# Key panels one after the other over all token blocks, with a warm-up of TensorE, in a decoder layer on eight cores

## The chip, the cores and the metric

The kernel runs on the 8 cores of one Trainium2 chip. Each core computes 64 of the 512 token rows of the output; what it needs of the other rows (keys, values) it computes itself, so there is no exchange between cores. The metric is the device time in microseconds of the slowest core.

## What is computed

The reference is one layer with three branches (a gated short convolution, sparse attention over the tokens that an indexer chooses, attention into 256 memory tokens), merged, and then a feed-forward part with a convolution. The change touches the start, where the keys of all 512 tokens are made:

```python
xn = rmsnorm(x, g_mix)
proj = xn @ w_in                       # columns for b, c, h, q, k, v, indexer, ...
k = rmsnorm(k.reshape(B, T, N_HEADS, HEAD_DIM), k_norm_g)
...
score = einsum('qh,qhs->qs', wi, relu(einsum('qhd,sd->qhs', qi, ki)))
_, sel = lax.top_k(score, k_sel)       # then softmax attention over k[sel], v[sel]
...
x = x + merged @ w_o
x = x + (silu(gate) * val) @ w_down
```

## The kernel before

`plan()` writes out one list of steps, and each engine (TensorE = `pe`, ScalarE = `act`, VectorE = `dve`, GpSimd = `pool`) walks that same list in order and does its own part of each step. So a step's place in the list is its place in the queue of every engine that takes part in it. SyncE (`sp`) issues the transfers in an order of its own. Waits are on semaphores.

Weights come in panels of up to 128 x 2048 f32 (1 MB). A `("split", p)` step has ACT write the high part of panel p (`whi`, L839) and `("split low", p)` has DVE write the low part (`wlo`, L1040), in two pieces each; panel 0 has steps of its own (`"split first"`, L829 and L1031), in quarters. A product is then three matmuls for each of its 8 slices of the contraction: high x high, high x low, low x high (L1181 to L1183). `("features", g)` does the same splitting for the token matrix in feature-major form: groups 0 and 1 are the two halves of token block 0, group 2 is block 1, group 3 is blocks 2 and 3, group 4 the core's own 68 rows (`xo`), each with ACT writing `xn_hi` or `xo_hi` (L807) and DVE the low part (L992).

The keys have two panels, ("k", 0) and ("k", 1), of 256 columns each, and four token blocks of 128. `product("product", ("k", half, b // 2), b % 2)` is block b with panel `half`: 24 matmuls of 256 columns. Two blocks share a PSUM bank. When a bank is full, ACT takes Squares of it (`sq`, L696, which waits for the norms of its two blocks), DVE reduces them (L903, L905), GpSimd takes the power (L661, L666), DVE normalises the bank in the step `"chain norm"` (`qn`, L1053), TensorE transposes it (`"turn"`, L1200) and ACT copies it to `kT` (L753). `chain(key)` puts the chain norm two products later and the turn four products later (five for the last bank). `("norm", i)` has ACT square and sum token block i (L795) as soon as its tokens have landed, DVE take the mean (L980) and GpSimd the power (L640); i = 4 (`TB`) is the core's own rows, tensor `x_rows`.

After the keys come the two halves of the indexer's query (`"qi"`), `"copy factors"` (DVE, L1000), `"key factors"` (TensorE multiplies them with the identity, L1388), the indexer's key (`"ki"`), the queries, and then `("idx", h)` (L1402), whose scores feed the top-k rounds.

The function `panel_columns` and the places of the panels in SBUF aren't changed. `load_panel(p)` makes SyncE wait until the panel that had the place before has its low part; panel 4 takes the place of panel 0, panel 5 that of panel 1.

Of the kernel before, what the change touches and what calls it, by code (L numbers as in the profile page):

```python
# [24 lines left out]
P = 128  # L25
# [9 lines left out]
TB = T // P  # L35
# [11 lines left out]
N_RAW, N_SPLIT = 4, 4  # L47
# [12 lines left out]
KI_AT = IH * ID - QI_COLS  # L60
LAG = 4
HL_A = 12
DOWN = [(k, 2) for k in range(0, FT - 2, 2)] + [(FT - 2, 1), (FT - 1, 1)]
N_COLUMNS = 3 * 2 * FT + 40

# [6 lines left out]
def plan():  # L72
# [11 lines left out]
    def add(*s):  # L84
        steps.extend(s)
# [5 lines left out]
    def product(*s):  # L91
        add(s)
        for entry in agenda:
            entry[0] -= 1
        for entry in [e for e in agenda if e[0] <= 0]:
            add(entry[1])
            agenda.remove(entry)

    def chain(key):
        later(2, ("chain norm", key))  # L100
        later(5 if key == ("k", 1, TB // 2 - 1) else 3 if key[0] == "km" else 4, ("turn", key))
# [1 line left out]
    indexer = [("idx", h) for h in range(IH)]  # L103
    rounds = [("topk", r) for r in range(TOPK // 8)]
    add(("consts",), ("features", 0), ("split first", 0), ("split first", 1), ("features", 1))
    add(*(("split first", q) for q in range(2, 4)), ("split", 1), ("split low", 1), ("features", 2),
        ("features", 3))
    for p, (kind, i) in enumerate(panels):
        if kind == "k":

            for b in range(TB) if i == 0 else ():
                for half in range(2):
                    if (b, half) == (1, 0):
                        add(("norm", 0), ("norm", 1))
                    if (b, half) == (2, 0):
                        add(("norm", 2), ("norm", 3), ("split", 2), ("split low", 2))
                    if (b, half) == (2, 1):
                        add(("features", 4), ("norm", TB))
                    if (b, half) == (TB - 1, 0):
                        add(("split", 3), ("split low", 3))  # L120
                    if (b, half) == (TB - 1, 1):
                        add(("split", N_SPLIT), ("split low", N_SPLIT))
                    product("product", ("k", half, b // 2), b % 2)
                    if b % 2 == 1:
                        chain(("k", half, b // 2))
            continue
        if (kind, i) == ("wo", 3):
            add(("turn", ("x2", 0)))
# [100 lines left out]
def hybrid_layer(nc, x, x_features, x_rows, row_features, row_pos, mem, mem_features, columns, panel_weights, out):  # L229
# [100 lines left out]
    with ExitStack() as ctx:  # L330
# [16 lines left out]
        ident = sb("ident", [P, P])  # L347
# [67 lines left out]
        t_bank, s_bank, o_bank = bank[3:5], bank[5:7], bank[O_BANK]  # L415
# [132 lines left out]
        def _(sp):  # L548
# [34 lines left out]
            def load_features(g, at):  # L583
                sp.dma_start(x_feat[:, at], x_features[:, at]).then_inc(feat_landed[g], 16)

            half = KD // 2
            load_features(0, slice(0, half * P))
            first = raw[0][:, :].rearrange("p (k n) -> p k n", k=KD)
            sp.dma_start(first[:, 0:half, :], source[0][:, 0:half, :]).then_inc(first_landed, 16)
            load_features(1, slice(half * P, KD * P))  # L590
            sp.dma_start(first[:, half:KD, :], source[0][:, half:KD, :]).then_inc(raw_landed[0], 16)
            load_panel(1)
            load_features(2, slice(KD * P, KD * 2 * P))
            load_features(3, slice(KD * 2 * P, KD * T))
            for i in range(3):
                load_tokens(i)
            load_panel(2)
# [580 lines left out]
        def _(pe):  # L1178
            def product(o, a, b, start, stop):

                pe.matmul(o, a[0], b[0], start=start, stop=False)  # L1181
                pe.matmul(o, a[1], b[0], start=False, stop=False)  # L1182
                return pe.matmul(o, a[0], b[1], start=False, stop=stop)  # L1183
# [194 lines left out]
                last.then_inc(turn_ready, 1)  # L1378

            pe.wait_ge(pool_const, 2)  # L1380
            for step in steps:
                kind = step[0]
                if kind == "key factors":
# [3 lines left out]
                    for b in range(TB):  # L1387
                        last = pe.matmul(tb[0:ID + IH, b * P:(b + 1) * P], factors[:, b, :], ident[:, :], start=True,  # L1388
                                         stop=True)
# [13 lines left out]
                elif kind == "score":  # L1403
# [5 lines left out]
                    if unit == "m":  # L1409
                        for i in range(2):  # L1410
                            last = pe.matmul(ps[0:R, i * M:(i + 1) * M], qmT[:, h + i, :], kmT[:, h + i, :], start=True,
                                             stop=True)
# [115 lines left out]
```

## Time and profile before

| | |
|---|---|
| time, median of 3 runs | 324.46 us (323.65 to 326.41) |
| profiled execution, span of the slowest core (core 7) | 325.2 us |
| spans of the eight cores | 317.5 to 325.2 us |
| PE, DVE, ACT busy on core 7 | 293.9, 262.9, 193.0 us |
| moved by DMA on core 7 | 85.3 MB, mean 262 GB/s |

For the profiled execution the page has the span, from the first to the last instruction; its time as a run is one of the same kind as the three timed ones and isn't listed apart. All times in the rows are microseconds from the start of a core's span. Granted clock 1.00 is TensorE at 2.4 GHz, 0.50 at 1.2 GHz.

### The profile page before, as it was taken

The page shows a single profiled execution, that of the slowest core. Times are in us where ns is not written, and L with a number is a line of the kernel's source. Part 1 is how long each engine was busy: PE and PEld are TensorE (multiplying, and loading weights), DVE is VectorE, ACT ScalarE, POOL GpSimd, SP SyncE. Part 2 cuts the span into 40 slices and gives each one's busy share as a digit, 9 for nine tenths or more (in the row PEclk, how much of TensorE's full clock was granted, in tenths as well). Part 3 has the DMA queues.
Part 4 walks back from the last instruction along what each step waited for, and adds up shares of the span by engine and source line. Part 5 has one row for each costly group of instructions (what it writes and reads, how often), then busy time and mean ns, then how long its engine had stood idle before and what let it go on. Part 6 is the DMA issues. An engine that isn't in the chain of part 4 may idle for free.

```text
span 325.2 us, 5266 instructions; the slowest of 8 cores (317.5 to 325.2 us)
## 1 busy us (share of the span) xinstructions
PE 293.9 (90%) x1970; PEld 231.8 (71%) x1970; DVE 262.9 (81%) x475; ACT 193.0 (59%) x322; POOL 28.9 (9%) x38
## 2 busy tenths in 40 slices
PE   0459999899999989999999999889999999999944
PEld 0459995699848985355566755557999899999822
DVE  0555697986599999898987889994378999999984
ACT  0667896972385247476589687644255466667621
POOL 2001664060010110000000000000000000000001
PEclk9969999999999999999999999999699999999995
DMA  6999999880159923999598999999968999999401
GB/s 110 255 286 336 308 347 327 286 303 2 25 192 289 317 84 124 332 329 337 199 363 269 301 322 340 320 319 353 340 243 312 313 327 321 344 344 338 196 2 33
DMA packets 13273, 85.30 MB, mean 262 GB/s; under 512 B 1532, under 2 KB 1660, under 8 KB 3904
## 3 DMA queue, kind: packets, MB, share of 16 engines
q1 hardware_dynamic: 12760, 83.83, 78.0%
q0 software_dynamic: 272, 1.05, 1.0%
q8 instruction: 16, 0.26, 0.3%
q10 hardware_dynamic: 216, 0.09, 0.2%
q14 instruction: 9, 0.07, 0.1%
HBM read 84.70 MB, written 0.26 MB: 261 GB/s over the span
## 4 chain that ended last, share of the span: by engine, by line
PE 40%; DVE 38%; DMA 8%; issue 5%; ACT 4%; SPq 4%; ACTq 0%; DVEq 0%
DVE wlo L1040 20%; PE bank L1181 10%; PE bank L1183 9%; PE bank L1182 9%; DMA x<-x_rows 8%; DVE taps L1145 3%; DVE conv L1154 3%; PE bank L1415 2%; ACT whi L839 2%; PE bank L1221 2%; PE bank L1200 2%; DVE work L1082 2%; PE bank L1436 2%; DVE taps L1140 1%; PE bank L1228 1%
## 5 line engine op out<-in xcount | busy, mean ns | idle before, releaser
L1040 DVE TENSOR_TENSOR wlo<-raw,whi 128x1024 fp32r<-128x1024 f32 (+2 forms) x119 | 136.6, 1189 | 19.6 <-ACT whi L839 19.1
L839 ACT ACTIVATE whi<-raw 128x1024 fp32r<-128x1024 f32 (+2 forms) x120 | 116.4, 1022 | 8.6 <-DMA raw<-panel 5.0
L1228 PE MATMUL bank<-x_t,raw 128*128 128x66 f32 x352 | 55.2, 255 | 1.2 <-DVE x_t L967 0.6
L1228 PEld LDWEIGHTS bank<-x_t,raw 128*128 128x128 f32 x352 | 52.4, 194 | 1.7 <-issue 0.8
L1181 PE MATMUL bank<-whi,xn_hi 128*128 128x256 f32 x128 | 38.1, 297 | 16.0 <-DVE wlo L1031 12.4
L1181 PEld LDWEIGHTS bank<-whi,xn_hi 128*128 128x128 f32 x128 | 25.9, 202 | 16.5 <-issue 12.4
L1182 PE MATMUL bank<-whi,xn_lo 128*128 128x256 f32 x128 | 37.6, 293 | 0.0
L1183 PE MATMUL bank<-wlo,xn_hi 128*128 128x256 f32 x128 | 37.5, 293 | 0.0
L1181 PE MATMUL bank<-whi,xo_hi 128*68 128x512 f32 (+2 forms) x96 | 36.1, 380 | 0.0
L1182 PE MATMUL bank<-whi,xo_lo 128*68 128x512 f32 (+2 forms) x96 | 34.9, 367 | 0.0
L1183 PE MATMUL bank<-wlo,xo_hi 128*68 128x512 f32 (+2 forms) x96 | 34.9, 366 | 0.0
L1182 PEld LDWEIGHTS bank<-whi,xn_lo 128*128 128x128 f32 x128 | 25.9, 203 | 0.2
L1183 PEld LDWEIGHTS bank<-wlo,xn_hi 128*128 128x128 f32 x128 | 25.8, 202 | 0.0
L1246 PE MATMUL bank<-whi,xo_lo 128*66 128x256 f32 x80 | 25.0, 312 | 0.0
L1242 PE MATMUL bank<-whi,xo_hi 128*66 128x256 f32 x80 | 25.0, 312 | 0.0
L1247 PE MATMUL bank<-wlo,xo_hi 128*66 128x256 f32 x80 | 22.6, 282 | 0.0
L661 POOL TENSOR_TENSOR c_stats<-c_stats,m_half 128x8 f32<-128x8 f32 (+3 forms) x8 | 16.4, 2051 | 56.1 <-DVE c_stats L905 56.1
L1181 PEld LDWEIGHTS bank<-whi,xo_hi 128*68 128x68 f32 (+1 forms) x96 | 14.0, 146 | 10.3 <-issue 3.2
L824 ACT ACTIVATE silu<-conv 128x128 f32<-128x128 f32 x11 | 3.4, 311 | 27.9 <-DVE conv L1154 27.9
L1183 PEld LDWEIGHTS bank<-wlo,xo_hi 128*68 128x68 f32 (+1 forms) x96 | 13.9, 145 | 6.7
L1181 PE MATMUL bank<-whi,memn_hi 128*128 128x256 f32 x64 | 18.6, 291 | 0.0
L1182 PE MATMUL bank<-whi,memn_lo 128*128 128x256 f32 x64 | 18.0, 281 | 0.0
(210 smaller groups left out, 549.1 us busy)
## 6 DMA issues: line engine op xcount, KB each, us to landing
raw<-panel SPq DMA_DIRECT2D x71, 1024.0 KB, 9.9
raw<-panel SPq DMA_DIRECT2D x4, 512.0 KB, 13.0
x_tok<-x SPq DMA_DIRECT2D x4, 512.0 KB, 18.5
raw<-panel SPq DMA_DIRECT2D x2, 592.0 KB, 21.4
x_feat<-x_features SPq DMA_DIRECT2D x1, 1024.0 KB, 16.6
mem_feat<-mem_features SPq DMA_DIRECT2D x1, 1024.0 KB, 18.9
mem_tok<-mem POOLq DMA_DIRECT2D x1, 1024.0 KB, 11.1
x_feat<-x_features SPq DMA_DIRECT2D x2, 256.0 KB, 8.4
```

Of the source, the lines that this page charges most:

```text
L661: pool.tensor_tensor(st[:, 16:16 + n], st[:, 8:8 + n], m_half[0:rows, 0:n], ALU.pow).then_inc(c_pow, 1)
L839: act.activation(whi[split_at[p] % N_SPLIT][:, sl], raw[place[p]][:, sl], ACT.Copy)\
L1040: dve.tensor_tensor(wlo[at][:, sl], raw[place[p]][:, sl], whi[at][:, sl], ALU.subtract)\
L1145: dve.scalar_tensor_tensor(taps[:, at], up_t[:, i * UPR + 1:i * UPR + 1 + OWN], col(tap_f(1, (i // 2) * FT + 2 * j + i % 2)), taps[:, at], ...
L1154: dve.scalar_tensor_tensor(conv[:, j % 2, at], up_t[:, i * UPR + 2:i * UPR + 2 + OWN], col(tap_f(2, (i // 2) * FT + 2 * j + i % 2)), taps[ ...
L1181: pe.matmul(o, a[0], b[0], start=start, stop=False)
L1182: pe.matmul(o, a[1], b[0], start=False, stop=False)
L1183: return pe.matmul(o, a[0], b[1], start=False, stop=stop)
L1228: return pe.matmul(ps[:, c * UPR:(c + 1) * UPR], w[:, k, c * P:(c + 1) * P], x2_t[:, k, :], start=start, stop=stop)
L1242: pe.matmul(tb[0:UPR, 0:COLS], x2_hi[:, k, :], w[0][:, k, :], start=k == 0, stop=False)
L1246: pe.matmul(tb[0:UPR, 0:COLS], x2_lo[:, k, :], w[0][:, k, :], start=False, stop=False)
L1247: last = pe.matmul(tb[0:UPR, 0:COLS], x2_hi[:, k, :], w[1][:, k, :], start=False, stop=k == KD - 1)
```

## The change

Three things change. The key products go panel by panel: blocks 0 to 3 with panel 0, then blocks 0 to 3 with panel 1, with the norms, splits and features placed anew between them; features 2 and 3 stand before the split of panel 1. SyncE issues features 2 and 3 before panel 1. And before its first step TensorE multiplies the 128 x 128 identity with itself 30 times, into a bank that the first transposes use later.

```diff
--- before.py
+++ after.py
@@ -60,6 +60,7 @@
 KI_AT = IH * ID - QI_COLS
 LAG = 4
 HL_A = 12
+WARM = 30
 DOWN = [(k, 2) for k in range(0, FT - 2, 2)] + [(FT - 2, 1), (FT - 1, 1)]
 N_COLUMNS = 3 * 2 * FT + 40
 
@@ -103,26 +104,26 @@
     indexer = [("idx", h) for h in range(IH)]
     rounds = [("topk", r) for r in range(TOPK // 8)]
     add(("consts",), ("features", 0), ("split first", 0), ("split first", 1), ("features", 1))
-    add(*(("split first", q) for q in range(2, 4)), ("split", 1), ("split low", 1), ("features", 2),
-        ("features", 3))
+    add(*(("split first", q) for q in range(2, 4)), ("features", 2), ("features", 3), ("split", 1), ("split low", 1))
     for p, (kind, i) in enumerate(panels):
         if kind == "k":
 
-            for b in range(TB) if i == 0 else ():
-                for half in range(2):
-                    if (b, half) == (1, 0):
-                        add(("norm", 0), ("norm", 1))
-                    if (b, half) == (2, 0):
-                        add(("norm", 2), ("norm", 3), ("split", 2), ("split low", 2))
-                    if (b, half) == (2, 1):
-                        add(("features", 4), ("norm", TB))
-                    if (b, half) == (TB - 1, 0):
-                        add(("split", 3), ("split low", 3))
-                    if (b, half) == (TB - 1, 1):
-                        add(("split", N_SPLIT), ("split low", N_SPLIT))
-                    product("product", ("k", half, b // 2), b % 2)
-                    if b % 2 == 1:
-                        chain(("k", half, b // 2))
+            for b in range(TB):
+                if (i, b) == (0, 1):
+                    add(("norm", 0), ("norm", 1))
+                if (i, b) == (0, 2):
+                    add(("norm", 2), ("split", 2), ("split low", 2))
+                if (i, b) == (0, 3):
+                    add(("norm", 3))
+                if (i, b) == (1, 0):
+                    add(("features", 4), ("norm", TB))
+                if (i, b) == (1, 1):
+                    add(("split", 3), ("split low", 3))
+                if (i, b) == (1, 3):
+                    add(("split", N_SPLIT), ("split low", N_SPLIT))
+                product("product", ("k", i, b // 2), b % 2)
+                if b % 2 == 1:
+                    chain(("k", i, b // 2))
             continue
         if (kind, i) == ("wo", 3):
             add(("turn", ("x2", 0)))
@@ -589,9 +590,9 @@
             sp.dma_start(first[:, 0:half, :], source[0][:, 0:half, :]).then_inc(first_landed, 16)
             load_features(1, slice(half * P, KD * P))
             sp.dma_start(first[:, half:KD, :], source[0][:, half:KD, :]).then_inc(raw_landed[0], 16)
-            load_panel(1)
             load_features(2, slice(KD * P, KD * 2 * P))
             load_features(3, slice(KD * 2 * P, KD * T))
+            load_panel(1)
             for i in range(3):
                 load_tokens(i)
             load_panel(2)
@@ -1378,6 +1379,8 @@
                 last.then_inc(turn_ready, 1)
 
             pe.wait_ge(pool_const, 2)
+            for _ in range(WARM):
+                pe.matmul(t_bank[1][:, 0:P], ident[:, :], ident[:, :], start=True, stop=True)
             for step in steps:
                 kind = step[0]
                 if kind == "key factors":
```

With it the list begins so: features 0, split first 0 and 1, features 1, split first 2 and 3, features 2, features 3, split 1; product (k,0) block 0; norm 0, norm 1; block 1; norm 2, split 2; block 2; norm 3; block 3; chain norm of bank (k,0,0); features 4, norm 4; product (k,1) block 0; split 3; block 1; turn (k,0,0), chain norm (k,0,1); block 2; split 4; block 3; turn (k,0,1), chain norm (k,1,0), copy factors, split 5; qi; split 6; qi; turn (k,1,0), chain norm (k,1,1), key factors, ki. Before, it was: features 0, split first 0 and 1, features 1, split first 2 and 3, split 1, features 2, features 3; the products of block 0; norm 0, norm 1; those of block 1; norm 2, norm 3, split 2; (k,0) block 2; chain norm (k,0,0), features 4, norm 4; (k,1) block 2; chain norm (k,1,0), split 3; (k,0) block 3; turn (k,0,0), split 4; (k,1) block 3; turn (k,1,0), copy factors, split 5; qi; chain norm (k,0,1), split 6; qi; chain norm (k,1,1), key factors, ki, turn (k,0,1).

## Rows read from the trace of the kernel before

**Rows 1.** Spans and mean granted clocks of three cores.

```profile
core 1: 317.5 us, clock 0.994
...
core 3: 322.1 us, clock 0.980
...
core 7: 325.2 us, clock 0.964
```

**Rows 2.** Timeline, core 7, PE: start, duration, instruction, idle and releaser.

```profile
12.40 0.55 PE L1181 MATMUL bank<-whi,xn_hi 128*128 128x256 f32 x1 [12.40 <-DVE wlo L1031]
...
20.39 0.58 PE L1181 MATMUL bank<-whi,xn_hi 128*128 128x256 f32 x1 [3.62 <-DVE wlo L1040]
...
25.62 0.28 PE L1181 MATMUL bank<-whi,xn_hi 128*128 128x256 f32 x1
...
28.47 0.28 PE L1181 MATMUL bank<-whi,xn_hi 128*128 128x256 f32 x1
...
43.48 0.31 PE L1181 MATMUL bank<-whi,xo_hi 128*68 128x148 f32 x1
...
46.85 0.23 PE L1183 MATMUL bank<-wlo,xo_hi 128*68 128x148 f32 x1
...
47.29 1.07 PE L1388 MATMUL bank<-ident,factors 128*40 128x128 f32 x8 [0.21 <-DVE factors L1000]
...
48.28 0.43 PE L1181 MATMUL bank<-xn_hi,whi 128*40 128x512 f32 x1
...
62.27 0.48 PE L1402 MATMUL bank<-k_stack,q_stack 96*68 96x512 f32 x1
```

**Rows 3.** Timeline, core 7, ACT, 18 to 45 us.

```profile
18.02 2.00 ACT L839 ACTIVATE whi<-raw 128x1024 fp32r<-128x1024 f32 x2 [3.38 <-DMA raw<-panel]
...
23.91 3.31 ACT L807 ACTIVATE xn_hi<-x_feat,cst 128x256 fp32r<-128x256 f32 x8 [1.11 <-DMA x_feat<-x_features]
...
30.22 0.84 ACT L696 ACTIVATE sq<-bank,n_stats 128x256 f32<-128x256 f32 x2 [0.92 <-POOL n_stats L640]
...
39.33 1.06 ACT L795 ACTIVATE rl<-x 68x1024 f32<-68x1024 f32 x1 [1.20 <-DMA x<-x_rows]
...
40.38 1.27 ACT L839 ACTIVATE whi<-raw 128x592 fp32r<-128x592 f32 x2
...
42.84 2.00 ACT L839 ACTIVATE whi<-raw 128x1024 fp32r<-128x1024 f32 x2
...
44.74 0.82 ACT L696 ACTIVATE sq<-bank,n_stats 128x256 f32<-128x256 f32 x2
```

**Rows 4.** Timeline, core 7, DVE, 37 to 47 us.

```profile
37.02 0.68 DVE L1053 TENSOR_TENSOR qn<-bank,c_stats 128x512 f32<-128x512 f32 x1
...
37.62 1.68 DVE L992 SCALAR_TENSOR_TENSOR xo_lo<-row_feat,cst,xo_hi 128x68 fp32r<-128x68 f32 x8
...
42.55 0.68 DVE L903 TENSOR_REDUCE c_stats<-sq 128x8 f32<-128x512 f32 x1
...
46.20 0.68 DVE L903 TENSOR_REDUCE c_stats<-sq 128x8 f32<-128x512 f32 x1
...
47.00 0.23 DVE L1000 COPY factors<-n_stats 128x160 f32<-128x160 f32 x1
```

**Rows 5.** Timeline, core 4, ACT and PE: the same three steps.

```profile
37.38 1.06 ACT L795 ACTIVATE rl<-x 68x1024 f32<-68x1024 f32 x1 [2.75 <-DMA x<-x_rows]
...
45.34 1.07 PE L1388 MATMUL bank<-ident,factors 128*40 128x128 f32 x8 [1.97 <-DVE factors L1000]
...
60.29 0.48 PE L1402 MATMUL bank<-k_stack,q_stack 96*68 96x512 f32 x1
```

**Rows 6.** Windows, core 7: busy per engine, granted clock, DMA share, GB/s.

```profile
0.00:40.00 40.00, 23.98 (x170) 23.80 (x171) 19.45 (x52) 23.41 (x54) 8.90 (x20) 0.91 0.91 257
...
20.00:25.00 5.00, 4.61 (x21) 4.61 (x22) 4.12 (x12) 3.56 (x12) 0.00 (x0) 0.50 0.96 325
```

**Rows 7.** Windows, core 3, 45 to 65 us, same columns.

```profile
45.00:65.00 20.00, 18.64 (x100) 11.90 (x99) 15.86 (x22) 14.39 (x23) 5.81 (x4) 0.91 0.88 291
```

## The prediction

> **What bounds the kernel now.** First the spans of the cores [rows 1]: the time is that of the slowest, core 7, so the working follows core 7; the spread of 7.7 us says that something differs between cores that run one program. The three timed runs have a median of 324.46 us (323.65 to 326.41), and the profiled execution's span of 325.2 us lies 0.7 above it: I make the sum against 325.2 and take 0.7 off at the end.
>
> Next the timeline of TensorE on core 7 [rows 2]. It starts at 12.40, stands still for 3.62 us until panel 1 is split (20.39), and then works nearly without a gap until it multiplies the norm factors at 47.29 (L1388, "key factors"). A 256-column matmul lasts 0.55 and 0.58 us at the two starts and 0.28 us later, where 24 of them pass from 25.62 to 28.47, one every 0.119 us; from 20 to 25 us it was 21 in 4.61 us, one every 0.22 [rows 2, 6]. That is the clock: for 20 to 25 us the windows view grants 0.50, which is 1.2 GHz of 2.4, after the engine stood still. So the change aims at two real things, an idle of 3.62 us and about 5.1 us (20.39 to 25.5, the last matmul ahead of the 25.62 row) at half clock.
>
> But does the end follow TensorE here? L1388 waits for the factors, a copy on DVE (L1000). On core 7 that wait is small (0.21). The timelines of ACT and DVE [rows 3, 4] say what stands behind it: ACT waits 1.20 us for x_rows, which lands at 39.33, and everything up to the factors is in its queue behind that: norm TB, the split of panel 3 (40.38), a Square, a copy of kT, the split of panel 4 (42.84), the Square of the last key bank (44.74); then DVE's reduction (46.20) and L1000 (47.00). From the start of norm TB to L1388 it is 7.96 us. Core 4 [rows 5] has its norm TB at 37.38 and L1388 at 45.34, again 7.96, and there TensorE had waited 1.98 us for it. Over the cores this distance is 7.96 or 7.97 five times (0, 3, 4, 6, 7), 8.02 and 8.21 on cores 1 and 2 and 9.58 on core 5, the only one on which TensorE was late by much. So on the slow cores the key stage ends when x_rows has landed plus ACT's queue, not when TensorE is through. From there to the first indexer matmul (L1402) it is 14.95 to 14.99 us on seven cores, as on 4 and 7 [rows 2, 5], and from L1402 to the end 259.3 to 260.3 us on six cores (core 7: 262.9, core 3: 260.9, each with a second drop of the clock near 227 us). Whatever moves L1388 moves the end by the same amount; whatever moves only TensorE ahead of it moves nothing.
>
> **The change part by part.** *Order of transfers.* Panel 1 landed at 18.0, features 3 at 23.9 (ends of ACT's waits [rows 3]), so the 1.5 MB of features 2 and 3 took 5.9 us. With panel 1 last, features 2 land at some 16.4, features 3 at 20.0, panel 1 at 23.9 (estimates: 3.9 us for panel 1's megabyte). All that follows has the same bytes before it, so token blocks, row features, panel 3 and x_rows land as before. GpSimd's part (the powers for the norms) keeps its order behind DVE's means. On SyncE one later issue moves: panel 5 takes the place of panel 1 and waits for its low half, now near 27.4 instead of 21.5; panel 4 and the rows of x are issued before that, the memory features and panel 6 behind it wait too. Split 5, which reads panel 5, stands behind the Square of 44.74 in ACT's queue, so I take 0.
>
> *The warm-up.* One 128-column f32 matmul costs 0.25 us at full clock (four in 0.99 us from 47.29 to the next one, [rows 2]), hence 0.5 at half. 30 of them cost 7.4 us at full and 14.9 at half clock; they start near 1.5 us, when the identity is there. With half clock for about 5 us they end near 11.4, between 8.9 and 16.4 at the bounds. TensorE starts at 12.40 on core 7; even an end of 16.4 is covered, since the next paragraph has TensorE waiting 3 us later on. If nothing covered it, it would cost 4.
>
> *The products.* Block 0 ends near 16.2, block 1 (24 matmuls every 0.119, so 2.85 us) near 19.4. Blocks 2 and 3 wait for features 3: from 20.9, the first paced by the eight splits of 0.41 us, to 27.2. The halves with panel 1 follow: DVE has its first low piece near 26.2, so they are not late; blocks 0 and 1 end at 32.9. The remaining two would end at 38.9 with the transposes, where the qi products now start at 43.48: 4.6 us earlier.
>
> *Where TensorE then waits.* In the new order the transpose of the first key bank stands before product (1, block 2). It needs that bank normalised on DVE, which is queued behind the reduction of the second bank, whose Square on ACT waits for norm 3. ACT: features 3 until 23.3, split 1 to 25.9, norms 0 and 1 (1.05 each) to 28.0, 0.92 of waiting as in the row at 30.22, Square 0.84, norm 2, split 2 (1.18), norm 3 to 33.0, 0.9 of waiting, Square to 34.8; DVE 0.69 + 0.17 + 0.68 gives 36.3. So TensorE stands from 32.9 to 36.4, 3.5 us, nearly the 3.62 of [rows 2]. The idle is moved, not removed. Then 0.36 for the transposes and two products: 42.5 at full clock.
>
> *Behind x_rows.* ACT's queue after norm TB has the same items in number and length (split 3, one Square, one kT copy, split 4, the last Square), so 39.33 leads to 46.20 as before. But two steps have moved in front of the factors. On DVE the normalising of bank (k,1,0) now precedes L1000: +0.60 (from its start at 37.02 to the next, 37.62 [rows 4]). On TensorE the transposes of that bank precede L1388, and those of (k,0,1) precede the two qi products; the latter wait for a normalising that stands behind norm TB on DVE: 42.55 + 0.69 + 0.17 + 0.60 gives 43.9, and from there 0.36 + 3.37 (43.48 to 46.85, [rows 2]) + 0.36 gives 48.1 for L1388 instead of 47.29: **+0.9**, on every core where x_rows ends the wait. The transposes that stood behind the ki product are saved there, but the following steps wait for DVE, not for TensorE, so that gives 0.
>
> *The clock.* The wait of 3.5 us is one of a kind the trace shows: after 3.62 us on core 7 the clock was low, and stayed so for 5.1 us of work [rows 2, 6]; on core 3, after waits of 1.4 and 2 us, a part of 45 to 65 us was low (0.91, [rows 7]); cores 0, 4 and 6 had the same 2 us without a drop. 5.1 us at half clock cost 2.5 us: the two products end at 45.0 instead of 42.5. Against 43.9, from when the transposes can go, 1.1 us is left: L1388 at 49.2, **+1.9**. Bounds: no drop, +0.9; 6.8 us (core 3's drop was 20 us x 0.09 x 2, some 3.4 to 3.6, and two of those make core 7's, which began while it still stood) cost 3.4 and leave 2.0, so +2.9.
>
> On this point the Trainium skill, "TensorE: Matmul & The Clock Gate", section "HAM oscillation", holds that an engine which waits for data before each piece of work begins each piece slow; by it the warm-up gives nothing to the work behind a later wait. By the same page's Part 1 activity releases the clock, and had TensorE no wait after the start, the sum would be the second rival below.
>
> **Sum.** 325.2 + 1.9 is 327.1 for this execution, less 0.7: 326.4; I take **326.3 us**, +0.6%.
>
> **Rivals.** *Slower.* The drop falls where it is on the path whole. If norm 3 is not late (tokens landing earlier relative to the products), TensorE reaches the transposes of (k,0,1) at 38.9 and waits until 43.9, 5 us, and the clock is low through the qi and ki products, which nothing covers. The longest drop costs 3.4 there, with the order +4.3: 328.8. For it: no other work of TensorE stands in that wait. Against it: the early wait takes most of the idle away. It decides as soon as more than some 3 us of idle end at 43.9.
>
> *TensorE was the bound.* All of the 4.6 us goes through, 319.9. For it: core 7's wait at L1388 is only 0.21 us, and core 5 was late. Against: the 7.96 us of five cores.
>
> *x_rows lands earlier.* It is issued at 13.4 and lands at 39.33 although what was ordered up to it (7.7 MB) was passed well before by others: 40 us at a mean of 257 GB/s [rows 6] are 10 MB. (The sizes are those of the transfers in their order.) If panel 5's megabyte, now asked for 6 us later, leaves bandwidth to the slowest transfer, 1 MB at the 0.3 to 0.4 MB per us of [rows 6] is 2.6 to 3.3 us at most, and with the +0.9 it gives -1.7 to -2.4: 322.1 to 322.8. The Trainium skill, "DMA: Bandwidth & Descriptors", section "Queues, rings and completion order", says that a DMA engine takes descriptors in ring order; by that a later panel does not stand before x_rows, and the gain is 0. No row here shows single engines.
>
> *No drop of the clock.* Only the order counts: +0.9, 325.4.
>
> **Chances.** Forecast (+1.1 to +2.9) 0.47; order alone 0.19; slower rival 0.16; x_rows earlier 0.09; TensorE the bound 0.09. 1%, or 3.2 us, is about what a measurement of this kernel can tell from no change. Faster by over 1% takes the fourth and a small part of the third: 0.11. Slower by over 1% takes the slower rival and, as the slowest of eight cores counts and the runs spread by 2.7 us, a part of the forecast: 0.22. Same: 0.67. The range leaves out TensorE the bound and the far end of the slower rival: 322.2 to 329.2.
>
> **What the profile would show.** TensorE from near 1.5 us, at full clock at the first product; features 2 and 3 before panel 1; a wait of 3 to 4 us of TensorE for the first normalised bank (L1053), a low clock behind it; x_rows landing as before and L1000 7.7 + 0.6 us behind norm TB; L1388 to L1402 still 15 us. The prediction is wrong if the slow cores' x_rows moves by over 2 us, if L1388 stays within 8.0 us of norm TB, or if the distance from L1402 to the end isn't the same.

## The result and the profile after

| | before | changed |
|---|---|---|
| time, median | 324.25 us (323.65 to 326.41, 4 runs) | 340.82 us (340.39 to 353.44, 4 runs) |
| ratio | | 1.0495, 95% interval 1.0424 to 1.0565 |
| span of the slowest core, profiled | 325.2 us (core 7) | 338.9 us (core 5) |

The changed kernel is 5% slower in this measurement; 326.3 us and a range up to 329.2 were forecast. Each of its four executions had two or three neighbouring pairs of cores at a lower clock and some per cent longer, and the four of the kernel before, by their times, had none, so the ratio compares two states of the chip as well as two kernels. The spans and mean clocks of its cores (compare [rows 1]):

```profile
core 0: 324.0 us, clock 0.975
core 1: 322.7 us, clock 0.984
core 2: 336.8 us, clock 0.895
core 3: 337.4 us, clock 0.896
core 4: 338.2 us, clock 0.891
core 5: 338.9 us, clock 0.893
core 6: 322.1 us, clock 0.979
core 7: 316.1 us, clock 0.989
```

Four cores need as long as before, and four, two neighbouring pairs, 16 to 17 us more at a lower mean clock. The line of the page that shows the granted clock of core 5 in 40 slices says when:

```profile
PEclk9998788888888888888888889999999999999997
```

The windows of core 5 (stretch, length; busy time and count of PE, PEld, DVE, ACT, POOL; clock; DMA share; GB/s; compare [rows 6]):

```profile
20.00:25.00 5.00, 5.00 (x45) 5.00 (x44) 2.58 (x4) 4.09 (x6) 1.09 (x2) 1.00 0.99 337
30.50:37.30 6.80, 4.65 (x22) 4.65 (x23) 4.58 (x15) 4.99 (x15) 2.53 (x3) 0.50 1.00 323
38.00:40.00 2.00, 2.00 (x20) 2.00 (x19) 1.97 (x5) 2.00 (x3) 1.07 (x1) 1.00 0.97 377
...
65.00:200.00 135.00, 135.00 (x728) 94.14 (x728) 103.65 (x165) 69.51 (x121) 9.45 (x10) 0.81 0.60 204
205.00:300.00 95.00, 91.41 (x681) 75.67 (x680) 83.17 (x153) 56.45 (x80) 0.55 (x1) 1.00 0.97 326
```

and the same stretch on core 7 of the same execution:

```profile
65.00:200.00 135.00, 133.03 (x777) 90.06 (x776) 117.44 (x179) 82.53 (x133) 5.02 (x8) 1.00 0.71 248
```

From 20 to 25 us the clock is full, where [rows 6] had 0.50 on core 7; but in the profile before only cores 6 and 7 were low there, and core 5 was not. It is 0.50 from 30.5 to 37.3, around the wait that was forecast. Then comes a level that no row of before showed: **0.81**, from near 40.5 us to near 204, and full clock again after that although TensorE is as busy as before. In those 135 us core 5 gets through 728 matmuls, core 7 through 777.

TensorE of core 5 (compare [rows 2]; L1383 is the warm-up, L1201 the transposes, L1391 was L1388; the others moved by one line; one f32 matmul with the identity leaves two records, so x60 are the 30 of the warm-up):

```profile
1.53 9.38 PE L1383 MATMUL bank<-ident 128*128 128x128 f32 x60 [1.53 <-POOL m_half L623]
10.67 0.36 PE L1182 MATMUL bank<-whi,xn_hi 128*128 128x256 f32 x1
10.87 0.28 PE L1183 MATMUL bank<-whi,xn_lo 128*128 128x256 f32 x1
...
32.65 1.12 PE L1201 MATMUL bank<-ident,qn 128*128 128x128 f32 x4 [4.08 <-DVE qn L1054]
33.42 0.56 PE L1182 MATMUL bank<-whi,xn_hi 128*128 128x256 f32 x1
...
45.16 0.70 PE L1201 MATMUL bank<-ident,qn 128*128 128x128 f32 x4
45.80 1.25 PE L1391 MATMUL bank<-ident,factors 128*40 128x128 f32 x8
```

Its ACT and DVE (compare [rows 3, 4]):

```profile
15.43 3.31 ACT L808 ACTIVATE xn_hi<-x_feat,cst 128x256 fp32r<-128x256 f32 x8 [0.68 <-DMA x_feat<-x_features]
20.12 2.01 ACT L840 ACTIVATE whi<-raw 128x1024 fp32r<-128x1024 f32 x2 [1.38 <-DMA raw<-panel]
...
34.82 1.06 ACT L796 ACTIVATE rl<-x 68x1024 f32<-68x1024 f32 x1 [1.81 <-DMA x<-x_rows]
```

```profile
31.91 0.69 DVE L1054 TENSOR_TENSOR qn<-bank,c_stats 128x512 f32<-128x512 f32 x1
...
42.88 0.69 DVE L1054 TENSOR_TENSOR qn<-bank,c_stats 128x512 f32<-128x512 f32 x1
43.49 0.23 DVE L1001 COPY factors<-n_stats 128x160 f32<-128x160 f32 x1
```

What the reader is to see: TensorE waits 4.08 us for the first normalised bank (2.9 to 4.5 on the eight cores, 3.5 forecast) and starts again at half clock (0.56 for 256 columns); six of the eight cores were at half clock there, cores 2 and 7 were not. On DVE the normalising of (k,1,0) stands right in front of L1001. From norm TB (34.82) to L1391 it is 10.98 us here, where it was 7.96 in [rows 5]. From L1391 to the first indexer matmul (L1405) it is 14.96 to 14.99 on the four cores at full clock and 15.97 to 15.99 on the other four; from L1405 to the end 259.7 to 260.7 and 277.1 to 277.9. So the key stage costs about 2 us more on the mean of the eight cores (8.20 to 10.24), near what was forecast, and the stages behind it, which the change doesn't touch, cost some 18 us more, on four cores.

### The profile page after: what moved, and what is told of

Read it like the earlier page. It is cut to its first block, busy times and chain, and to the rows that moved or that the text cites. A ratio compares the mean times of both kernels' runs of the same rounds, so it can differ in the third digit from the quotient of the medians.

```text
span 338.9 us, 5386 instructions; the slowest of 8 cores (316.1 to 338.9 us)
## 1 busy us (share of the span) xinstructions
PE 319.2 (94%) x2030; PEld 249.3 (74%) x2030; DVE 263.4 (78%) x475; ACT 193.3 (57%) x322; POOL 26.8 (8%) x38
## 4 chain that ended last, share of the span: by engine, by line
PE 54%; DVE 30%; DMA 5%; ACT 5%; issue 4%; SPq 1%; POOL 1%; DVEq 0%; ACTq 0%
DVE wlo L1041 17%; PE bank L1182 13%; PE bank L1184 12%; PE bank L1183 12%; PE bank L1222 5%; DMA raw<-panel 5%; PE bank L1201 3%; PE bank L1418 3%; DVE taps L1146 3%; ACT whi L840 3%; DVE conv L1155 2%; PE bank L1439 2%; DVE taps L1141 1%; DVE up_t L1137 1%; ACT x_tok L796 1%
## 5 line engine op out<-in xcount | busy, mean ns | idle before, releaser
L1229 PE MATMUL bank<-x_t,raw 128*128 128x66 f32 x352 | 54.2, 251 | 0.9 <-DVE x_t L968 0.6
L1182 PE MATMUL bank<-whi,xo_hi 128*68 128x512 f32 (+2 forms) x96 | 37.9, 398 | 0.0
L1183 PE MATMUL bank<-whi,xo_lo 128*68 128x512 f32 (+2 forms) x96 | 36.8, 386 | 0.0
L1184 PE MATMUL bank<-wlo,xo_hi 128*68 128x512 f32 (+2 forms) x96 | 36.7, 386 | 0.0
L1182 PEld LDWEIGHTS bank<-whi,xn_hi 128*128 128x128 f32 x128 | 27.1, 211 | 0.9 <-DVE wlo L1032 0.6
L1183 PEld LDWEIGHTS bank<-whi,xn_lo 128*128 128x128 f32 x128 | 27.0, 211 | 0.2
L1184 PEld LDWEIGHTS bank<-wlo,xn_hi 128*128 128x128 f32 x128 | 27.0, 211 | 0.0
L1182 PE MATMUL bank<-whi,memn_hi 128*128 128x256 f32 x64 | 20.2, 315 | 0.0
L662 POOL TENSOR_TENSOR c_stats<-c_stats,m_half 128x8 f32<-128x8 f32 (+3 forms) x8 | 14.2, 1769 | 68.2 <-DVE c_stats L906 68.2
L1183 PE MATMUL bank<-whi,memn_lo 128*128 128x256 f32 x64 | 19.4, 303 | 0.0
## 6 DMA issues: line engine op xcount, KB each, us to landing
raw<-panel SPq DMA_DIRECT2D x2, 592.0 KB, 20.1
```

What stands on the lines that cost most here:

```text
L662: pool.tensor_tensor(st[:, 16:16 + n], st[:, 8:8 + n], m_half[0:rows, 0:n], ALU.pow).then_inc(c_pow, 1)
L1229: return pe.matmul(ps[:, c * UPR:(c + 1) * UPR], w[:, k, c * P:(c + 1) * P], x2_t[:, k, :], start=start, stop=stop)
```

## The experiments

The times of executions are of the slowest core. In part of the executions, of the kernel before too, one or more of the pairs of cores (0,1), (2,3), (4,5), (6,7) work at 0.81 for a long stretch; it shows as a mean clock of the core below 0.91. In the 334 executions of the experiments it was both cores of a pair 170 times and never one core alone. Ratios below are from executions without it (a few more, whose dies differed or which were over 1.5% above the kernel's fastest, are left out as well); the share of executions with a pair at 0.81 is counted beside them. Some ratios rest on few executions: two of again3, three of late_norm and of gap_old3, four of again, warm10 and late_turn.

Three measures are used. *Key stage*: from the start of norm TB to the factor products in the profile, mean of the eight cores, and its smallest value. *Core span*: mean over eight cores in executions without 0.81, against the kernel before on the same chip. *0.81*: executions with at least one pair at that level.

| kernel | key stage, mean (least) | core span | ratio, interval | 0.81 | before, same chip |
|---|---|---|---|---|---|
| before | 8.20 (7.96) | | | | |
| again | 10.06 (9.07) | +1.6 | 1.0033 (0.9966 to 1.0101) | 5 of 10 | 3 of 31 |
| no_warm | 9.92 (9.07) | +1.6 | 1.0051 (0.9993 to 1.0110) | 5 of 12 | same |
| warm10 | 9.67 (9.07) | +1.3 | 1.0026 (0.9968 to 1.0084) | 7 of 11 | same |
| warm_only | 8.20 (7.96) | -0.3 | 1.0026 (0.9967 to 1.0085) | 1 of 10 | same |
| fill | 9.15 (9.07) | +0.8 | 1.0009 (0.9944 to 1.0074) | 5 of 12 | 11 of 19 |
| late_norm | 9.36 (8.61) | +1.5 | 1.0101 (1.0025 to 1.0178) | 9 of 12 | same |
| late_turn | 10.91 (10.51) | +3.0 | 1.0101 (1.0005 to 1.0196) | 0 of 4 | same |
| gap_old | 11.68 (10.36) | | none | 5 of 6 | same |
| again2 | 10.14 (9.07) | +1.9 | 1.0056 (1.0021 to 1.0091) | 4 of 13 | 0 of 29 |
| late_turn2 | 10.49 (9.05) | +2.2 | 1.0107 (1.0074 to 1.0140) | 0 of 12 | same |
| unhooked | 14.69 (12.25) | +9.5 | 1.0307 (1.0263 to 1.0351) | 0 of 6 | same |
| unhooked_old | 5.03 (4.46) | +0.6 | 1.0029 (0.9997 to 1.0060) | 3 of 13 | same |
| again3 | 10.25 (9.07) | +2.7 | 1.0079 (1.0012 to 1.0146) | 11 of 14 | 19 of 35 |
| fill3 | 9.19 (9.07) | +1.0 | 1.0046 (0.9997 to 1.0096) | 7 of 12 | same |
| gap_old3 | 11.66 (9.32) | +2.8 | 1.0085 (1.0010 to 1.0161) | 11 of 14 | same |
| late_turn_fill | 9.53 (9.04) | +0.8 | 0.9990 (0.9945 to 1.0036) | 7 of 12 | same |
| late_turn3 | 10.87 (9.20) | +1.9 | 1.0081 (1.0040 to 1.0122) | 1 of 12 | 2 of 23 |
| late_turn_fill2 | 9.72 (9.05) | +0.7 | 1.0028 (0.9986 to 1.0070) | 1 of 12 | same |

### The change again, and its parts alone

again is the changed kernel. The others:

```diff
-WARM = 30
+WARM = 0          # no_warm: the new order alone (WARM = 10: warm10)
```

```diff
             pe.wait_ge(pool_const, 2)
+            for _ in range(WARM):      # warm_only: kernel before, WARM = 30
+                pe.matmul(t_bank[1][:, 0:P], ident[:, :], ident[:, :], start=True, stop=True)
```

> The changed kernel once more, unaltered, as the control of this job. The clock of 0.81 that its first four executions showed on four or more cores, from about 40 us on for 164 us, is either the work's doing (theory 1: it comes back in most executions, 340 us again, ratio 1.05) or that chip's and hour's (theory 2: this job shows none, and the time is 324 to 327 us, as forecast from the queues).

> The change without the 30 identity matmuls, all else as changed. Theory A, the warm-up brings the 0.81 clock by adding matmul work ahead of the products on all cores at once: without it no core falls to 0.81, and the time is 324 to 328 us. Theory B, the order of the products brings it: 0.81 on four cores or more and about 340 us. The queue theory alone (order on ACT and VectorE behind x_rows) gives 325 to 327 us, as TensorE has waits of 3 to 4 us later on in which a cold start disappears.

> The kernel before with the 30 identity matmuls ahead of its first step, nothing else. Theory A (the warm-up brings the 0.81 clock): about 340 us, ratio near 1.05, four cores at a mean clock near 0.9. Theory B (the order brings it): no 0.81; the first products run at full clock, but on the cores with a late x_rows the end does not move, so 322 to 325 us, ratio 0.99 to 1.00.

> The change with 10 identity matmuls instead of 30: they end near 6 us instead of 10, so TensorE stands for some us before its first product. Theory A with a dose: 0.81 on fewer cores or in fewer executions, 325 to 340 us. Theory A without one: as with 30, 340 us. Theory B: 340 us, as the order is the changed one.

Measured, in this order: medians of all executions 335.07, 328.15, 324.62 and 339.79 us, beside the table's ratios. The order makes the whole difference of the key stage (9.92 without any warm-up, 8.20 with the warm-up alone); the warm-up is worth nothing that these runs can tell. It doesn't even keep the clock up in the old order: in the profile of warm_only five of the eight cores were low somewhere from 16 to 25 us, behind waits for the first splits, in that of the kernel before only two, and the last key product ended at 39.1 us on the mean in warm_only and at 39.2 before. The three kernels with the new order had 0.81 in 17 of 33 executions, the two old orders in 4 of 41. So on this chip it came with the order, not with the identity matmuls, and it isn't fixed to the kernel: the same program has it in one execution and not in the next, where again was expected to have it in most executions or in none. In the profile of no_warm it is on cores 0 to 3, from near 41 us for 162 us.

### The terms of the sum, one at a time

late_norm puts the normalising of (k,1,0) behind L1001 again, one product later:

```diff
-        later(2, ("chain norm", key))
-        later(5 if key == ("k", 1, TB // 2 - 1) else 3 if key[0] == "km" else 4, ("turn", key))
+        later(3 if key == ("k", 1, 0) else 2, ("chain norm", key))
+        later(5 if key in (("k", 1, 0), ("k", 1, TB // 2 - 1)) else 3 if key[0] == "km" else 4, ("turn", key))
```

> The change with the normalising of key bank (k,1,0) one product later, behind the copy of the factors, and its transposes behind the ki product, as these two steps stood in the kernel before for bank (k,0,1). Queue theory: the distance from the start of norm TB to the key factors on TensorE falls from 9.1 to 10.8 us by 0.4 to 1.0 us, and where no core's clock is at 0.81 the time falls by the same 0.4 to 1.0 us against the change. Theory that only the clock drop near 35 us makes that distance long: no difference. Neither touches how often 0.81 comes: about every second execution in both.

L1001 goes back to 7.67 us behind norm TB, from 8.28: that is the +0.60 of the sum. Of the key stage it gives 0.46 at the least (8.61 for 9.07), the rest stays with the transposes on TensorE. Whether the time gains by it isn't shown: +1.5 us of core span from three executions, where the change had +1.6 on another chip and +1.9 and +2.7 on two more.

fill keeps TensorE at work in the wait for the first bank:

```diff
+                    for _ in range(12 if key == ("k", 0, 0) else 0):      # ahead of the transposes of this bank
+                        pe.matmul(t_bank[1][:, 0:P], ident[:, :], ident[:, :], start=True, stop=True)
```

> The change with 12 more identity matmuls (3 us at full clock) in front of the transposes of the first key bank, so that TensorE does not stand still there. Theory R, the pause and the restart of dense products bring 0.81: it becomes rare, as in the kernel before (3 of 35 executions). Theory D, the amount of matmul work up to 40 us brings it: it comes more often than with the change, in over half of the executions. In both the half clock between 30 and 41 us is gone, and the undisturbed time is 0 to 2 us below the change.

> The change with the pause near 30 us filled by 12 identity matmuls. Theory R (the pause and the restart of the key products bring 0.81): clearly rarer than in the change beside it, at most 1 in 8. Theory D (the amount of matmul work before 40 us, or the order as such): as often as the change. Where no core is at 0.81, 0.5 to 1 us below the change in the mean of the cores, since the half clock near 35 us is gone.

TensorE of core 7 of fill, and its window:

```profile
30.73 2.84 PE L1355 MATMUL bank<-ident 128*128 128x128 f32 x24
35.10 0.66 PE L1202 MATMUL bank<-ident,qn 128*128 128x128 f32 x4 [1.53 <-DVE qn L1055]
```

```profile
30.00:40.00 10.00, 8.47 (x74) 8.28 (x73) 7.54 (x20) 8.33 (x22) 4.96 (x7) 1.00 1.01 331
```

A wait of 1.53 us is left and the clock stays at 1.00, on the other seven cores too. The key stage is then 9.07 to 9.51 us on all eight cores: the order term alone, +0.95 on the mean of 8.20 and +1.1 on the least value (7.96 to 9.07), and what fill takes off the mean of the change, 0.9 to 1.1 us, is the term of the half clock. Beside again3 on the same chip fill3 also takes 1.7 us off the core span, from five and three executions.

The mean hides where that term lies. In the six profiles of the new order without a filler (after, again, no_warm, warm10, again2, again3) norm TB began later than 37 us on eleven cores. Nine of these were at half clock behind the wait, and on seven of the nine the key stage was 9.07 to 9.11 us, as in fill: half clock cost them nothing. It costs mostly on cores whose x_rows lands early, where TensorE is behind the other engines: there ACT's Square of the last key bank can wait for products that TensorE makes at half clock. Core 7 of again, with its norm TB at 32.56 and a key stage of 11.91, ACT:

```profile
40.34 0.84 ACT L697 ACTIVATE sq<-bank,n_stats 128x256 f32<-128x256 f32 x2 [2.27 <-PE bank L1184]
```

late_turn does the transposes of (k,0,0) two products later, where the wait of TensorE falls behind x_rows:

```diff
-        later(5 if key == ("k", 1, TB // 2 - 1) else 3 if key[0] == "km" else 4, ("turn", key))
+        later(6 if key == ("k", 0, 0) else 5 if key == ("k", 1, TB // 2 - 1) else 3 if key[0] == "km" else 4, ("turn", key))
```

late_turn_fill is the same with 20 identity matmuls ahead of the transposes of (k,0,1).

> The change with the transposes of the first key bank two products later. The slower rival of the prediction: TensorE goes through all eight key products without its wait of 3 to 4 us near 33 us, then waits some 5 us for the second bank behind x_rows, and the half clock lies on the qi and ki products: L1388 to L1402 grows from 15 to 16.5 us or more, and the undisturbed time is 1 to 3 us above the change. If the wait near 33 us with the restart after it is what brings 0.81, that moves to later or its frequency changes; if the density of the products brings it, it stays at about one execution in two.

> The kernel with the transposes of the first key bank two products later, repeated. It had 0.81 in none of four executions, where kernels beside it had it in half. If the pause near 30 us followed by dense products brings 0.81 (theory R), it stays at none or few of ten or more, clearly fewer than the change beside it. If the four were luck, it comes as often. Undisturbed 327.9 us again, the slower rival's place for the half clock.

> The kernel with the first transposes two products later (0.81 in 0 of 16 executions), with 20 identity matmuls (5 us at full clock) in its wait for the second bank, so that TensorE has work from the first product to the indexer. Theory R: no pause, no 0.81, 0 in 10 or more. Theory H, it is the pause and the half clock near 40 us that keeps the draw low and spares this kernel: with the pause filled 0.81 comes in a third or more. Undisturbed, the half clock on qi and ki is gone: 1 to 2 us below the late transposes alone, 325 to 327 us.

Core 7 of late_turn2, TensorE and window, and the window of late_turn_fill:

```profile
38.85 0.66 PE L1201 MATMUL bank<-ident,qn 128*128 128x128 f32 x4 [3.81 <-DVE qn L1054]
```

```profile
37.00:45.00 8.00, 6.15 (x59) 5.98 (x60) 7.88 (x13) 5.98 (x9) 5.74 (x5) 0.79 1.00 353
```

```profile
37.00:45.00 8.00, 7.50 (x81) 7.31 (x80) 5.97 (x11) 7.66 (x14) 3.31 (x3) 1.00 0.98 380
```

(0.79 is a mean over a part at 0.50 and a part at full clock.) This is the prediction's slower rival, built on purpose: 327.9 us in three measurements, where 328.8 was its price. The half clock lay on the qi products and so in the key stage; the stage from L1391 to L1405 stayed at 14.93 to 14.99 us, where the forecast of late_turn had 16.5 or more. In the last measurement the filler takes 1.2 us of it out of the core span (late_turn_fill2 beside late_turn3), and no kernel here beats the one before: late_turn_fill at 0.9990 is nearest.

### Is TensorE the bound?

unhooked and unhooked_old put norm TB and the copy of the factors right ahead of the last key product, norm TB later in the list than it was and the copy earlier, in the new order (with the transposes of both (k,0) banks two products later) and in the old:

```diff
-                    add(("features", 4), ("norm", TB))
+                    add(("features", 4))
...
-                    add(("split", N_SPLIT), ("split low", N_SPLIT))
+                    add(("norm", TB), ("copy factors",), ("split", N_SPLIT), ("split low", N_SPLIT))
...
-        if (kind, i) == ("qi", 0):
-            add(("copy factors",))
```

> The changed order with the norm of the own rows (norm TB) and the copy of the factors taken out from in front: they now stand before split 4 instead of before split 3 and behind the last bank, and the first two banks are transposed after the qi products. The queue theory: L1388 is then set by TensorE, which ends the key products near 39 us and comes to the factors near 42 to 44 us on every core, not 7.96 us or more behind x_rows; the slowest core gains 2 to 4 us on the kernel before, ratio 0.988 to 0.996. Rival, TensorE or another wait (the split of panel 3) takes the place: 0.996 to 1.005.

> The kernel before with the same two steps moved in the same way, the products in their old order and no warm-up. The queue theory: TensorE's end of the key products, 38 to 43 us, plus 3.4 us of qi products sets L1388, near 43 to 47 us: on the core with the latest x_rows nothing or 0.5 us is won, on the others 1 to 2 us; ratio 0.993 to 1.000. If it gains as much as with the new order (2 to 4 us), the new order and the warm-up had no part in it.

> The changed kernel unaltered, as the control beside the next three, with more executions. Where no core falls to 0.81, 0.3 to 0.6% above the kernel before (it was 326.2 against 324.8 us); 0.81 in about one execution in two. How often the kernel before shows 0.81 is taken from this same job, since it was 3 in 31 in one and 11 in 19 in another.

Core 3 of unhooked_old, ACT:

```profile
46.41 2.01 ACT L837 ACTIVATE whi<-raw 128x1024 fp32r<-128x1024 f32 x2 [2.33 <-DMA raw<-panel]
...
51.76 1.28 ACT L714 ACTIVATE k_stack<-rl 32x512 fp32r<-32x512 f32 x2 [2.36 <-DVE rl L909]
```

The factor products now come 5.0 us behind norm TB instead of 8.2, but norm TB itself was moved, so times from the start of the span say more: on the mean of the eight cores the factor products begin at 43.1 us instead of 44.6 (one profile each), and the first indexer matmul at 60.5 instead of 59.7, because ACT and DVE then wait for panel 6 to land. So factor products that come sooner give nothing here (ratio 1.0029, where 0.993 to 1.000 was expected). What a TensorE that is done sooner gives is seen in late_turn_fill: its last key product ends at 35.0 us on the mean of the cores, 39.2 in the kernel before, its clock is full on all eight cores from 16 to 46 us, and still the key stage is at least 9.04 us and the core span 0.8 us longer. So the 4.6 us of the rival "TensorE was the bound" don't go through: it is refuted. In the changed kernel itself that product ends no sooner, at 40.9 us.

unhooked was expected to gain 2 to 4 us and lost 9.5 of core span. The same landing stops more there. Core 2, ACT and TensorE:

```profile
50.95 2.00 ACT L838 ACTIVATE whi<-raw 128x1024 fp32r<-128x1024 f32 x2 [3.98 <-DMA raw<-panel]
```

```profile
54.18 1.90 PE L1389 MATMUL bank<-ident,factors 128*40 128x128 f32 x8 [6.76 <-ACT kT L752]
```

The copy of kT stands behind that split in ACT's queue, and TensorE needs its bank: a wait that isn't there in the change, made by moving a step past a split. The factor products begin at 50.7 us on the mean, 6.1 later than before, and the way from there to the indexer takes 16.6 to 17.7 us instead of 15.

### What brings the 0.81

gap_old is the kernel before with one added wait, so that TensorE pauses near 32 us in the old order too:

```diff
+                if (key, part) == (("k", 0, 1), 1):
+                    pe.wait_ge(feat_lo, KD * 4)
```

> The kernel before with one more wait: TensorE takes the last block with panel 0 only when the core's own rows have been split (features 4), which puts a pause of 2 to 4 us near 33 to 38 us into the old order. Theory R (pause and restart bring 0.81): 0.81 on at least one pair of cores in a third or more of the executions, as with the changed order (21 of 37). Theory D or something else in the new order: as rare as in the kernel before. Undisturbed time 0 to 3 us above the kernel before.

> The kernel before with one pause of 2 to 5 us before its last products with panel 0. Theory R: 0.81 in a third or more of the executions, against nearly none for the kernel before beside it. Theory D: as rare as in the kernel before. It had 5 of 6 in a job in which the kernel before itself had 11 of 19, which told nothing.

> The changed kernel unaltered, as the control of this job: 0.3 to 0.6% above the kernel before where no core is at 0.81, and 0.81 on a pair of cores in a third to a half of the executions (9 of 23 in the two jobs in which the kernel before had 3 of 60).

> Changed kernel with the first transposes six products late, no filler: TensorE pauses near 37 us on every core and works at half clock until some 45 us, through the time at which pairs of cores fall to 0.81. Theory H (the half clock there spares the kernel the 0.81): no execution with a pair at 0.81 whatever the kernel before does on this chip, time 327.5 to 328.2 us, mean core span 1.5 to 2.5 us above the kernel before. Theory R (the 0.81 is a draw of the chip that this order does not touch; 0 of 16 so far was luck of the chips): as often as the same kernel with the filler, times near 339 us in those executions.

> The same kernel with 20 identity matmuls in the wait near 37 us, so full clock from 37 to 45 us. Both theories: pairs at 0.81 about as often as in the kernel before on this chip (7 of 12 beside 19 of 35 on the last one); executions without them 323 to 325 us. Under theory H it must have them clearly more often than the kernel without the filler where the chip shows them at all; under theory R equally often.

Core 1 of gap_old, windows:

```profile
34.00:40.00 6.00, 5.23 (x31) 5.23 (x32) 3.38 (x9) 2.32 (x6) 0.55 (x1) 0.72 1.03 377
40.00:65.00 25.00, 23.63 (x174) 17.84 (x173) 20.13 (x29) 19.72 (x31) 6.61 (x6) 1.00 0.84 273
70.00:220.00 150.00, 150.00 (x767) 101.06 (x766) 115.87 (x177) 81.99 (x132) 5.02 (x8) 0.81 0.70 220
230.00:300.00 70.00, 67.72 (x576) 61.52 (x574) 58.84 (x128) 38.35 (x61) 0.55 (x1) 1.00 0.95 313
```

Here it begins near 66 us, as in the profiles of again3 and gap_old3 (near 65), not near 40 as in the changed kernel and no_warm; it lasts 159 us.

The counts, against what each kernel would have had at the rate of the kernel before on the same chip: kernels with a wait of TensorE near 30 to 36 us and half clock behind it, in either order (again, no_warm, warm10, again2, again3, late_norm, gap_old, gap_old3), 57 of 92 executions with 0.81, where the rate of before gives 28.8. Kernels with a filler in the wait, 20 of 48, where it gives 21.0. So in the counts the pause near 32 us goes with twice as many executions at 0.81, on each of the four chips with more than the kernel before had, and full clock through it goes with no surplus. The forecasts that went by the pause missed in size, though: at most 1 in 8 for fill3 and none for late_turn_fill, and both had 7 of 12. Nor does a core need the half clock: core 2 of the changed kernel's profile fell to 0.81 without it, with its neighbour core 3, while cores 0, 1 and 6 had it and stayed at full clock. Against the pause as a law: late_turn, with a pause and half clock some 6 us later, has 1 of 28 (3.4 by the rate of before), and unhooked_old, with no added pause, has 3 of 13 where the kernel before had 0 of 29. The theory that half clock near 40 us spares a kernel expected none in late_turn3; it had one, and its twin with the filler, late_turn_fill2, one too, on a chip where the kernel before had 2 of 23. This pair tells nothing apart: the same chip had given the kernel before 19 of 35 some twelve minutes earlier. So the cause of the level stays open, and with it what decides between 0.81 and full clock in one execution.

## Why the prediction was wrong

**The step that failed is "The clock".** It knew two levels, 1.00 and 0.50, priced the low one at 1.0 us and had no third, and so took "from L1402 to the end" as a constant (259.3 to 260.3 us); a change of this distance was one of its own signs of being wrong. Measured: 0.81 for some 160 us on two pairs of cores, 277.1 to 277.9 us from L1405 to the end and 15.97 to 15.99 from L1391 to L1405; some 18 us in all. A stretch of 163 us at 0.81 holds 132 us of work at full clock, so a kernel that only TensorE bounds would lose 31 us; this one loses a little over half. That transfers and DVE bound the rest is likely, but no run separates it. Nothing in the trace of before warned of the level; the eight cores there had mean clocks of 0.964 to 0.994. The size of the miss is in part chance: in its three repeats the changed kernel had 0.81 in 20 of 37 executions, here in four of four.

**The warm-up** ended at 10.67 on core 5 (11.4 forecast), the first product ran at full clock, and as forecast that gave nothing behind the later wait. The drop at 20 to 25 us that the prediction aimed at was read from core 7 of the profile before; all other cores but core 6 were at full clock there.

**The order of transfers.** The order came as described, but features 3 had landed before 16 us and panel 1 at 20.1 on core 5, 4 us before the estimates of 20.0 and 23.9, which rested on core 7 of before. So everything up to x_rows was early by about 4 us on this core, and the wait fell at 28.6 to 32.65 instead of 32.9 to 36.4, with its length right.

**Behind x_rows.** The order term was +0.9 (by its own terms, 48.1 for 47.29, it is 0.8); fill and fill3 measure +0.95 and +0.99 on the mean, +1.1 on the least value, and L1001 +0.61 (8.28 for 7.67). **Half clock**: +1.0 in the sum, 0.9 to 1.1 by fill, but as a mean only. The sum put it on the core whose x_rows lands last, through the products that TensorE still has to do there; on seven of nine such cores it cost nothing, and on cores with an early x_rows the key stage grew to as much as 12.5 us, where 9.1 was the least. The change in the key stage, 8.20 to 10.06 to 10.25 in four profiles, is +1.9 to +2.1; the sum had +1.9, so that agreement is in part luck. Where no pair is at 0.81 the changed kernel's medians are 326.2, 326.35 and 326.3 us on three chips, at ratios of 1.0033, 1.0056 and 1.0079. That is near the sum, by the same luck, but all four recorded runs of the changed kernel had pairs at 0.81, and it is those that were forecast.

**The rivals.** TensorE as the bound: refuted (late_turn_fill). Slower: its wait exists and costs 1.9 to 3.0 us of core span (late_turn), with the half clock on the qi products alone, but isn't what the change runs into. x_rows earlier: norm TB begins at 33.6 to 39.3 us before and at 32.1 to 38.9 after; this scatter hides a gain of 1 us, and it stays undecided. None of the rivals had the mechanism that came.

**The range.** It left out everything over 329.2. The trace of one execution can't show a level that comes in some executions; three timed runs of before within 323.65 to 326.41 couldn't either. On the four chips of the experiments the kernel before itself was at 0.81 in 3 of 31, 11 of 19, 0 of 29 and 21 of 58 executions (two measurements on the last chip).

## What to carry to other kernels

Before explaining a difference of some per cent on eight cores, look at the spans and clocks of the cores: if pairs of cores carry it at a lower clock, compare executions without it, and count how often each kernel has it. An idle stretch of TensorE that is moved from one place to another is still there, here with half clock behind it on six of eight cores, and what it costs depends on whether TensorE is the late engine on that core. Identity matmuls inside such a wait gave 0.9 to 1.1 us of the key stage, ahead of the first product nothing. And a step that moves in front of the one that another engine waits for costs its own length wherever that queue sets the end, here 0.6 us on DVE and 0.5 on TensorE. A mean over the cores can agree with a sum that is wrong for each core: look at the waits of an early and of a late one.

## What the runs showed of the hardware

The granted clock had a third level, 0.81, for 159 to 164 us in the five profiles that show it (after, no_warm, again3, gap_old, gap_old3), always on both cores of a pair, beginning near 40 or near 65 us and ending while TensorE was still over 90% busy. Executions with one pair at 0.81 took 337.5 to 345.6 us, and 346.9 in one in which a second pair was partly low (0.93 and 0.92). Ten executions of the experiments took 353 to 357 us, and one of the recorded ones 353.4; there two or more cores had a mean clock of 0.80 to 0.83, as if the level had stood almost throughout, and none of them was profiled.

The Trainium skill, "TensorE: Matmul & The Clock Gate", Part 1, tells of a peak-current limiter that takes a whole die to 13/16 of the clock once three of its cores run dense matmuls, and holds it while the load lasts. The level agrees: 0.81 in the windows here. The extent doesn't: cores 2 and 3 were at 0.895 on the mean while cores 0 and 1 of the same die, with the same program, had 0.975 and 0.984, and the level ended near 204 us under unchanged load. Whether it is the same limiter no run here shows.
